# Turning the normed tiles by DMA: a hybrid decoder layer on eight cores, first norm

## The chip, the cores and the metric

The kernel runs on the 8 cores of one Trainium2 chip, each with its own share of the tokens, and no core talks to another. The metric is the device time of the slowest core in microseconds (us). The median of 3 runs before the change is 2012.93 us (2012.18 to 2014.76).

## The reference

The model is one layer: RMS norm, a combined input projection, two kinds of heads, an output projection with a residual, and a SwiGLU feed-forward. Cut to the part that the change touches:

```python
def rms_norm(x, g):
    xf = x.astype(jnp.float32)
    y = xf * lax.rsqrt(jnp.mean(xf * xf, axis=-1, keepdims=True) + NORM_EPS)
    return (y * g.astype(jnp.float32)).astype(x.dtype)

h = rms_norm(x, norm_mix)               # D_MODEL = 2048
proj = h @ w_in                         # 2048 x 5120: [u | q | k | v | g]
u, q, k, v, g = jnp.split(proj, ...)    # u: 1024 columns, input of the S5 heads
s5_out, s5_re, s5_im = s5_mixer(u, ...) # a complex diagonal scan over positions, per group of 16 channels
...                                     # retention heads from q, k, v, g
x = x + jnp.concatenate([s5_out, ret_out], axis=-1) @ w_out
h2 = rms_norm(x, norm_ffn)
gate, up = jnp.split(h2 @ w_ffn_in, 2, axis=-1)
x = x + (jax.nn.silu(gate) * up) @ w_ffn_out
```

## The kernel before

Each core handles 17 tiles of 128 tokens for the first norm and the S5 input u (`NT = 17`; eight of them only feed the states), and 9 of them (`NR = 9`) for the rest of the layer. A matmul contracts over partitions, so the normed tile, which has tokens on its partitions and the 2048 features along them, must be turned: 16 blocks of 128x128.

The first stage is a loop over the tiles t that every engine runs in its own order, held together by semaphores; nothing plans it, the order in the program is the order of work.

- SP (`block.sync`, L308 to L348) issues the loads of x into two buffers `xa`, and the stores of the turned tile into the DRAM tensor `hT_d`, from which later stages read it again. The load of tile t+2 waits until tile t is normed (L320), the store of t-1 waits until it is turned (L323).
- ScalarE squares and sums the tile (`norm_act_head`, L291; the squares themselves are dumped into `hb`, L296), takes the square root (L298), then copies the tile turned before out of PSUM (`turned_out`, L567: two copies of 1024 elements a partition, L573), then copies the projected u with even column block (L582), and on some tiles the turned operator Wop (L595).
- VectorE computes mean and reciprocal and writes the normed tile in bf16 into one of two buffers `hb` (`norm_dve_scale`, L282), casts u with odd column block into uT (L817), and builds the S5 operators Bp and Cop between tiles (L775 to L803), all in one order.
- TensorE turns tile t through PSUM banks 6 and 7 (`turn`, 16 transposes by an identity matrix, L404) and projects u for groups g of three tiles (the last group has two): eight steps `project(g, ct)` of 16 matmuls each (L417), spread over the three tiles that follow (`projected`). Step ct = 0 waits until all tiles of its group are turned (L411). Between them it turns Bp (L439).
- POOL loads the weights of the projection, `wblk`, four blocks that it casts to bf16 on the way.

The turned tiles lie in `ring`, two groups of three (`turned(t)`); a slot may be written again when its store has left (`s_hst`) and the projection of its former group is done (`s_u`). The other names: `n1` holds the semaphores of the first norm; its "tp" counts halves turned in PSUM, "ev" halves copied out, "hb" normed tiles.

When u is complete, the state matmuls of the S5 heads begin (`state_in`, L460), with scan tables and scans on VectorE, and after them the other stages, in order: outputs of S5 beside keys and values of the state tiles (L513), the heads proper (L1186, L1199), the output projection (L1505) and the feed-forward (L1528, L1552). The second norm uses the same helpers with other semaphores and is not changed.

Of the kernel before, what the change touches and what calls it, by code (L numbers as in the profile page):

```python
# [8 lines left out]
BF16 = mybir.dt.bfloat16  # L9
AF = mybir.ActivationFunctionType  # L10
# [3 lines left out]
NT = 17  # L14
# [22 lines left out]
def build():  # L37
    nc = bass.Bass("TRN2", target_bir_lowering=False)
    es = ExitStack()
    with es:  # L40
# [39 lines left out]
        def sem(name):  # L80
            return es.enter_context(nc.semaphore(name))
# [141 lines left out]
        s_hst = [sem("hT%d_out" % i) for i in range(6)]  # L223
        s_wblk = [sem("wblk%d_in" % i) for i in range(4)]
        s_cdve, s_cact, s_ident = sem("coef_dve"), sem("coef_act"), sem("ident_cast")
        n1 = {k: sem("n1_" + k) for k in ("sq", "ms", "sqrt", "rec", "hb", "tp", "ev")}
        s_u, s_uev = sem("u_mm"), [sem("u_ev%d" % i) for i in range(2)]
        s_zero, s_Bq, s_Bp, s_Cop, s_wt, s_wev, s_k, s_kev, s_ops = [sem(x) for x in (
            "ops_zeroed", "Bq_done", "Bp_done", "Cop_done", "W_tr", "W_ev", "K_mm", "K_ev", "ops_steps")]
# [7 lines left out]
        def turned(t):  # L237
            return ring[t // 3 % 2][:, t % 3]
# [34 lines left out]
        def norm_dve_scale(v, t, x_t, hbt, gam_ap, n):  # L273
            v.wait_ge(n["sq"], t + 1)
            v.tensor_scalar(out=small[:, 1:2], in0=small[:, 0:1], scalar1=1.0 / D, scalar2=EPS,
                            op0=ALU.mult, op1=ALU.add).then_inc(n["ms"], 1)
            v.wait_ge(n["sqrt"], t + 1)
            v.reciprocal(out=small[:, 2:3], in_=small[:, 3:4]).then_inc(n["rec"], 1)
            v.wait_ge(n["rec"], t + 1)
            if t >= 2:  # L280
                v.wait_ge(n["tp"], 2 * (t - 1))
            v.scalar_tensor_tensor(out=hbt, in0=x_t, scalar=small[:, 2:3], in1=gam_ap,  # L282
                                   op0=ALU.mult, op1=ALU.mult).then_inc(n["hb"], 1)
# [5 lines left out]
                          ).then_inc(n["ev0"], 1)  # L289

        def norm_act_head(a, t, x_t, hbt, n):  # L291
            if t >= 2:
                a.wait_ge(n["tp"], 2 * (t - 1))
            if t:
                a.wait_ge(n["rec"], t)
            a.activation(out=hbt, in_=x_t, func=AF.Square, accum_out=small[:, 0:1]).then_inc(n["sq"], 1)  # L296
            a.wait_ge(n["ms"], t + 1)
            a.activation(out=small[:, 3:4], in_=small[:, 1:2], func=AF.Sqrt).then_inc(n["sqrt"], 1)  # L298
# [7 lines left out]
        with nc.Block(no_gpsimd_drain=True) as block:  # L306
            @block.sync
            def _(sp):  # L308
                sp.dma_start(out=lam_t[:], in_=lam).then_inc(s_lam, 16)
                sp.dma_start(out=ident_f[:], in_=idn).then_inc(s_id, 16)  # L310
                sp.dma_start(out=xa[0][:], in_=xs[0]).then_inc(s_xa[0], 16)
                sp.dma_start(out=gam[:], in_=g3[0]).then_inc(s_gam, 16)
                sp.dma_start(out=xa[1][:], in_=xs[1]).then_inc(s_xa[1], 16)
                sp.dma_start(out=bst_t[:], in_=bst).then_inc(s_bc, 16)
                sp.dma_start(out=cst_t[:], in_=cst).then_inc(s_bc, 16)
                sp.dma_start(out=dsm_t[:], in_=dsm).then_inc(s_misc, 16)
                sp.dma_start(out=bglu_t[:], in_=bglu).then_inc(s_misc, 16)
                for t in range(NT + 1):
                    if t + 2 < NT:
                        sp.wait_ge(n1["hb"], t + 1)  # L320
                        sp.dma_start(out=xa[t % 2][:], in_=xs[t + 2]).then_inc(s_xa[t % 2], 16)
                    if t:
                        sp.wait_ge(n1["ev"], 2 * t)  # L323
                        sp.dma_start(out=hT_d[t - 1], in_=turned(t - 1)).then_inc(s_hst[(t - 1) % 6], 16)
                sp.wait_ge(s_u, NU)
                sp.wait_ge(s_Cop, 8)
                sp.dma_start(out=cnt_t[:], in_=cnt).then_inc(s_lam, 16)
                sp.dma_start(out=s5i_t[:], in_=s5i).then_inc(s_bc, 16)
                sp.dma_start(out=xkd[:], in_=kdec[:, 0:8, :]).then_inc(s_misc, 16)
                for i in range(6):  # L330
                    sp.wait_ge(s_hst[i], 16 * (3 if i < 5 else 2))
                for n in range(32):
                    if n in (1, 2):
                        sp.wait_ge(s_si, 6 + n)
                    elif n in (3, 4, 5):
                        sp.wait_ge(x_p, n - 2)
                    elif n in (6, 7):
                        sp.wait_ge(s_y, 6)
                    elif n in (18, 19):
                        sp.wait_ge(s_y, 12)  # L340
                    elif n:
                        sp.wait_ge(x_p, n - 1 if n < 18 else n - 3)
                    sp.dma_start(out=hTx[XSLOT[n]][:], in_=hT_d[n % 8]).then_inc(s_hTx[XSLOT[n]], 16)
                    if n >= 3:
                        sp.wait_ge(xd_k, n - 2)
                    sp.dma_start(out=xtab[n % 3][:], in_=rotd[n % 8]).then_inc(s_xtab[n % 3], 16)
                sp.wait_ge(s_wf, 8)
                sp.dma_start(out=s5p_o, in_=s5pf[:]).then_inc(s_fino, 16)  # L348
                sp.dma_start(out=s5s_o, in_=s5i_t[:]).then_inc(s_fino, 16)
                sp.wait_ge(s_fino, 32)  # L350
# [42 lines left out]

            @block.tensor
            def _(pe):
                def turn(t):
                    pe.wait_ge(n1["hb"], t + 1)
                    if t:
                        pe.wait_ge(n1["ev"], 2 * t)
                    for half in range(2):  # L400
                        ptb = ps[6 + half][:].bitcast(BF16)
                        for kk in range(8):
                            k = half * 8 + kk
                            ins = pe.transpose(ptb[:, kk * 128:(kk + 1) * 128], hb[t % 2][:, k * 128:(k + 1) * 128], ident[:])  # L404
                        ins.then_inc(n1["tp"], 1)

                def project(g, ct):
                    m = g * 8 + ct
                    nt = min(3, NT - g * 3)
                    if ct == 0:  # L410
                        pe.wait_ge(n1["ev"], 2 * (g * 3 + nt))  # L411
                    if g == 0 and ct % 2 == 0:
                        pe.wait_ge(s_wblk[ct // 2], 16)
                    if m >= 4:
                        pe.wait_ge(s_uev[m % 2], (m - 4) // 2 + 1)
                    for k in range(16):
                        ins = pe.matmul(ps[m % 4][:, 0:nt * 128], wblk[ct // 2][:, k, ct % 2 * 128:ct % 2 * 128 + 128], ring[g % 2][:, 0:nt, k, :],  # L417
                                        start=(k == 0), stop=(k == 15))
                    ins.then_inc(s_u, 1)

                pe.wait_ge(s_ident, 1)
                for t in range(21):
                    todo = projected(t)
                    if todo:
                        project(*todo[0])
                    if t < NT:
                        turn(t)
                    for g, ct in todo[1:]:
                        project(g, ct)

                    if t - 1 in W_AT:
                        c = W_AT.index(t - 1)
                        pe.wait_ge(s_Bp, c + 1)
                        if c:
                            pe.wait_ge(s_wev, 2 * c)
                        for r in range(2):
                            pt = ps[4 + r][:].bitcast(BF16)
                            for i in range(8):
                                ins = pe.transpose(pt[:, i * 128:(i + 1) * 128],  # L439
                                                   Bp[:, i, r].rearrange("p q c -> p (q c)"), ident[:])  # L440
                            ins.then_inc(s_wt, 1)
# [115 lines left out]
            def _(a):  # L557
# [6 lines left out]
                a.wait_ge(s_cdve, 4)  # L564
                a.activation(out=CS, in_=F1, func=AF.Sin).then_inc(s_cact, 1)

                def turned_out(t):  # L567
                    for half in range(2):
                        a.wait_ge(n1["tp"], 2 * t + half + 1)
                        if t >= 6 and half == 0:  # L570
                            a.wait_ge(s_hst[t % 6], 16 * (t // 6))
                            a.wait_ge(s_u, 8 * (t // 3 - 1))
                        a.activation(out=turned(t)[:, half * 8:half * 8 + 8, :],  # L573
                                     in_=ps[6 + half][:].bitcast(BF16)[:, 0:1024].rearrange("p (k t) -> p k t", k=8),
                                     func=AF.Copy).then_inc(n1["ev"], 1)

                def u_out(step):
                    for g, ct in projected(step):
                        if ct % 2 == 0:
# [4 lines left out]
                for t in range(22):  # L584
                    if t < NT:
                        a.wait_ge(s_xa[t % 2], 16 * (t // 2 + 1))
                        norm_act_head(a, t, xa[t % 2][:], hb[t % 2][:], n1)
                    if 0 < t <= NT:
                        turned_out(t - 1)
                    u_out(t - 1)  # L590
                    if t - 2 in W_AT:
                        ct = W_AT.index(t - 2)
# [1192 lines left out]
```

## Time and profile before

| | |
|---|---|
| median of 3 runs | 2012.93 us |
| the profiled execution | 2011.26 us |
| its span, first to last instruction of the slowest core | 2009.7 us |
| spans of the eight cores | 2004.5 to 2009.7 us |
| TensorE, VectorE, ScalarE, POOL busy | 92%, 42%, 23%, 15% |

The profile is that of one execution on the slowest core. Busy time is that of an engine's own instructions; the time of a matmul has a modelled end, so instructions of TensorE overlap a little. A view by windows gives the busy time of each engine in a stretch of the span, with the granted TensorE clock as a share of full speed and the mean busy share of the 16 DMA engines; that share counts packets in flight and can pass 1. A timeline merges instructions of one line that follow each other. SPq is the sequencer of SP that issues DMAs.

### The profile page before, as it was taken

To read this page: it belongs to the slowest core of one execution; us is meant where nothing else is said; L and a number is where in the kernel's file an instruction comes from. 1 tells how busy PE (TensorE), PEld (TensorE's weight loads), DVE (VectorE), ACT (ScalarE), POOL (GpSimd) and SP (SyncE) were. 2 spreads that over 40 slices of the span, in tenths; PEclk is the share of its full clock that TensorE was granted. 3 is DMA by queue.
4 is the path that set the end of the run, shared out by engine and by line. 5 is a ranking of instruction groups with operands and counts; after the bars stand their busy time and mean duration, and the time that the engine had idled before them with its cause. 6 is when DMAs were issued, how large, how long until landed. Compare 5 with 4: busy or idle time off the path is not lost.

```text
span 2009.7 us, 32396 instructions; the slowest of 8 cores (2004.5 to 2009.7 us)
## 1 busy us (share of the span) xinstructions
PE 1839.9 (92%) x12056; PEld 1007.6 (50%) x12056; DVE 846.0 (42%) x1566; ACT 461.5 (23%) x1090; POOL 291.5 (15%) x293
## 2 busy tenths in 40 slices
PE   1999376989999998899999999999999999999997
PEld 1656243445454554445545545554555455546653
DVE  6688885873455555125151122113211311231127
ACT  3654622323344444013100000000000000000024
POOL 3002101000333422010102200210121012101000
PEclk9999588999999999899999999999999999999999
DMA  9752329793745845771749853993598289809604
GB/s 219 218 155 72 68 69 161 163 217 128 96 58 62 108 82 114 184 81 20 103 48 138 116 67 48 135 119 36 83 128 105 21 111 120 105 1 126 63 22 168
DMA packets 308282, 207.88 MB, mean 103 GB/s; under 512 B 203040, under 2 KB 279200, under 8 KB 304416
## 3 DMA queue, kind: packets, MB, share of 16 engines
q0 software_dynamic: 263200, 111.16, 47.3%
q1 hardware_dynamic: 44928, 94.65, 15.5%
q8 instruction: 99, 1.62, 0.3%
q14 instruction: 55, 0.45, 0.1%
HBM read 289.12 MB, written 27.82 MB: 158 GB/s over the span
## 4 chain that ended last, share of the span: by engine, by line
PE 58%; ACT 0%; issue 0%; DVE 0%; DVEq 0%; ACTq 0%
PE ps L1528 34%; PE ps L1552 17%; PE ps L1505 6%; PE ps L270 0%; PE ps L1541 0%; DVE actT L1593 0%; ACT sil L1643 0%; ACT sqs L1649 0%; DVEq L1450 0%; ACT mixT L302 0%; ACT small L1656 0%; DVE small L1616 0%; DVE small L1619 0%; DVEq L1592 0%; ACTq L1642 0%
## 5 line engine op out<-in xcount | busy, mean ns | idle before, releaser
L1528 PE MATMUL ps<-mixT,wgu 128*128 128x384 bf16 x4224 | 689.0, 326 | 1.5 <-ACT mixT L302 1.3
L1528 PEld LDWEIGHTS ps<-mixT,wgu 128*128 128x128 bf16 x4224 | 413.1, 98 | 275.9 <-issue 1.8
L1552 PE MATMUL ps<-w,actT 128*128 128x512 bf16 x1584 | 342.8, 379 | 9.6 <-DVE actT L1593 9.6
L1593 DVE TENSOR_TENSOR actT<-sil,ps 128x384 bf16<-128x384 f32 x132 | 73.1, 554 | 598.3 <-ACT sil L1643 598.3
L1562 DVE TENSOR_TENSOR xn<-xn,ps 128x512 f32<-128x512 f32 x252 | 171.8, 686 | 261.1 <-PE ps L1552 177.1
L1643 ACT ACTIVATE sil<-ps 128x384 f32<-128x384 f32 x132 | 64.8, 491 | 908.3 <-PE ps L1528 908.3
L1552 PEld LDWEIGHTS ps<-w,actT 128*128 128x128 bf16 x1584 | 154.6, 98 | 197.2 <-issue 11.8
L1479 POOL DMA_DIRECT2D wgu<-w_f x88 | 101.0, 1153 | 596.7 <-PE ps L1528 533.2
L417 PE MATMUL ps<-ring,wblk 128*128 128x384 bf16 (+1 forms) x768 | 127.1, 325 | 16.6 <-ACT ring L573 12.6
L1199 PE MATMUL ps<-wqg,hTo 128*128 128x512 bf16 x576 | 137.4, 382 | 0.0
L513 PE MATMUL ps<-xw,hTx 128*128 128x512 bf16 x512 | 121.1, 392 | 17.8 <-DMA xw<-w_in 13.9
L1505 PE MATMUL ps<-wo,mixT 128*128 128x512 bf16 x576 | 128.2, 385 | 1.0 <-PEq L1119 1.0
L417 PEld LDWEIGHTS ps<-ring,wblk 128*128 128x128 bf16 x768 | 75.4, 100 | 60.8 <-issue 22.9
L1505 PEld LDWEIGHTS ps<-wo,mixT 128*128 128x128 bf16 x576 | 56.6, 99 | 69.7 <-issue 4.9
L513 PEld LDWEIGHTS ps<-xw,hTx 128*128 128x128 bf16 x512 | 48.9, 100 | 78.7 <-issue 26.8
L1199 PEld LDWEIGHTS ps<-wqg,hTo 128*128 128x128 bf16 x576 | 53.6, 98 | 52.5 <-issue 1.6
L1186 PE MATMUL ps<-xw,hTo 128*128 128x512 bf16 x288 | 64.9, 379 | 1.9 <-PEq L1068 1.9
L1186 PE MATMUL ps<-wkv,hTo 128*128 128x512 bf16 x288 | 65.1, 379 | 0.0
L1486 POOL DMA_DIRECT2D w<-w_f x11 | 8.2, 750 | 337.9 <-PE ps L1552 277.2
L404 PE MATMUL ps<-ident,hb 128*128 128x128 bf16 x272 | 20.8, 238 | 37.8 <-DVE hb L282 36.5
L1143 POOL TENSOR_TENSOR gs<-sg,gnw_t 128x256 f32<-128x256 f32 x36 | 30.1, 835 | 135.5 <-ACT sg L1357 135.5
L460 PE MATMUL ps<-uT,Wop 32*128 32x144 bf16 (+1 forms) x1024 | 24.1, 260 | 26.7 <-ACT wzp L608 14.7
(227 smaller groups left out, 1651.4 us busy)
## 6 DMA issues: line engine op xcount, KB each, us to landing
wgu<-w_f POOLq DMA_DIRECT2D x88, 512.0 KB, 9.7
w<-w_f POOLq DMA_DIRECT2D x11, 2048.0 KB, 17.6
xa<-xs SPq DMA_DIRECT2D x17, 1024.0 KB, 8.2
hTx<-hT_d SPq DMA_DIRECT2D x32, 512.0 KB, 6.8
xw<-w_in POOLq DMA_DIRECT2D x20, 512.0 KB, 11.9
xn<-xs SPq DMA_DIRECT2D x9, 1024.0 KB, 10.6
y<-yo SPq DMA_DIRECT2D x18, 512.0 KB, 2.7
hT_d<-ring SPq DMA_DIRECT2D x17, 512.0 KB, 9.0
```

The source lines that it names most:

```text
L417: ins = pe.matmul(ps[m % 4][:, 0:nt * 128], wblk[ct // 2][:, k, ct % 2 * 128:ct % 2 * 128 + 128], ring[g % 2][:, 0:nt, k, :], start=(k == ...
L513: ins = pe.matmul(ps[5 + n % 2][:], hTx[XSLOT[n]][:, k, :], xw[pi][k // 8][:, k % 8, :], start=(k == 0), stop=(k == 15))
L1143: g.tensor_tensor(out=gs[m % 2][:], in0=sg[m % 2][:], in1=gnw_t[:, hp * 256:hp * 256 + 256], op=ALU.mult).then_inc(g_gs, 1)
L1186: ins = pe.matmul(ps[n % 2][:], hTo[:, r, k, :], wkv[hp % 2][k // 8][:, k % 8, :], start=(k == 0), stop=(k == 15))
L1199: ins = pe.matmul(ps[2 + n % 2][:], hTo[:, r, k, :], wqg[hp % 2][half][:, k % 8, :], start=(k == 0), stop=(k == 15))
L1479: g.dma_start(out=wgu[fc % 3][:, :, x, :], in_=w_f1[:, c0:c0 + 128].rearrange("(k p) c -> p k c", p=128)).then_inc(s_wgu[fc % 3], 16)
L1505: ins = pe.matmul(ps[n % 4][:], mixT[:, k, ri * 128:(ri + 1) * 128], wout(hf, k, cb), start=(k == 0), stop=(k == 15))
L1528: ins = pe.matmul(ps[pb + x][:, 0:cn], wgu[fc % 3][:, k, x, :], h2T[:, k, c0:c0 + cn], start=(k == 0), stop=(k == 15))
L1552: ins = pe.matmul(ps[4 + cb][:], actT[k][:, ri * 128:(ri + 1) * 128], w2[k // 4][:, k % 4, cb * 512:(cb + 1) * 512], start=(k == 0), stop= ...
L1562: v.tensor_tensor(out=xn[:, ri, c0:c0 + 512], in0=xn[:, ri, c0:c0 + 512], in1=ps[bank][:], op=ALU.add).then_inc(s_out, 1)
L1593: v.tensor_tensor(out=actT[fi][:, c0:c0 + cn], in0=sil[n % 2][:], in1=ps[(n % 2) * 2 + 1][:, 0:cn], op=ALU.mult).then_inc(s_act, 1)
L1643: a.activation(out=sil[n % 2][:], in_=ps[(n % 2) * 2][:, 0:384], func=AF.Silu).then_inc(s_sil, 1)
```

## The change

The normed tile is no longer turned by TensorE and copied out of PSUM by ScalarE. SP issues 16 transposing DMAs per tile, each turning 128x128 elements of `hb` straight into the tile's slot of `ring`. Two semaphores `s_tr`, one for each `hb` buffer, count their landing (16 each, 256 a tile). ScalarE, before it dumps its squares into `hb` for tile t, waits for the transposes of t-2; TensorE's first step of a group waits for the transposes of its last two tiles; SP's store waits for the tile's transposes. The waits for a free slot of `ring` move from ScalarE to SP. `turn` and `turned_out` are gone.

```diff
--- before.py
+++ after.py
@@ -223,7 +223,8 @@
         s_hst = [sem("hT%d_out" % i) for i in range(6)]
         s_wblk = [sem("wblk%d_in" % i) for i in range(4)]
         s_cdve, s_cact, s_ident = sem("coef_dve"), sem("coef_act"), sem("ident_cast")
-        n1 = {k: sem("n1_" + k) for k in ("sq", "ms", "sqrt", "rec", "hb", "tp", "ev")}
+        n1 = {k: sem("n1_" + k) for k in ("sq", "ms", "sqrt", "rec", "hb")}
+        s_tr = [sem("hb%d_turned" % i) for i in range(2)]
         s_u, s_uev = sem("u_mm"), [sem("u_ev%d" % i) for i in range(2)]
         s_zero, s_Bq, s_Bp, s_Cop, s_wt, s_wev, s_k, s_kev, s_ops = [sem(x) for x in (
             "ops_zeroed", "Bq_done", "Bp_done", "Cop_done", "W_tr", "W_ev", "K_mm", "K_ev", "ops_steps")]
@@ -277,7 +278,7 @@
             v.wait_ge(n["sqrt"], t + 1)
             v.reciprocal(out=small[:, 2:3], in_=small[:, 3:4]).then_inc(n["rec"], 1)
             v.wait_ge(n["rec"], t + 1)
-            if t >= 2:
+            if t >= 2 and n is not n1:
                 v.wait_ge(n["tp"], 2 * (t - 1))
             v.scalar_tensor_tensor(out=hbt, in0=x_t, scalar=small[:, 2:3], in1=gam_ap,
                                    op0=ALU.mult, op1=ALU.mult).then_inc(n["hb"], 1)
@@ -289,7 +290,9 @@
                           ).then_inc(n["ev0"], 1)
 
         def norm_act_head(a, t, x_t, hbt, n):
-            if t >= 2:
+            if t >= 2 and n is n1:
+                a.wait_ge(s_tr[t % 2], 256 * (t // 2))
+            elif t >= 2:
                 a.wait_ge(n["tp"], 2 * (t - 1))
             if t:
                 a.wait_ge(n["rec"], t)
@@ -319,8 +322,16 @@
                     if t + 2 < NT:
                         sp.wait_ge(n1["hb"], t + 1)
                         sp.dma_start(out=xa[t % 2][:], in_=xs[t + 2]).then_inc(s_xa[t % 2], 16)
+                    if t < NT:
+                        sp.wait_ge(n1["hb"], t + 1)
+                        if t >= 6:
+                            sp.wait_ge(s_hst[t % 6], 16 * (t // 6))
+                            sp.wait_ge(s_u, 8 * (t // 3 - 1))
+                        for k in range(16):
+                            sp.dma_start(out=turned(t)[:, k, :], in_=hb[t % 2][:, k * 128:(k + 1) * 128],
+                                         transpose=True).then_inc(s_tr[t % 2], 16)
                     if t:
-                        sp.wait_ge(n1["ev"], 2 * t)
+                        sp.wait_ge(s_tr[(t - 1) % 2], 256 * ((t - 1) // 2 + 1))
                         sp.dma_start(out=hT_d[t - 1], in_=turned(t - 1)).then_inc(s_hst[(t - 1) % 6], 16)
                 sp.wait_ge(s_u, NU)
                 sp.wait_ge(s_Cop, 8)
@@ -393,22 +404,12 @@
 
             @block.tensor
             def _(pe):
-                def turn(t):
-                    pe.wait_ge(n1["hb"], t + 1)
-                    if t:
-                        pe.wait_ge(n1["ev"], 2 * t)
-                    for half in range(2):
-                        ptb = ps[6 + half][:].bitcast(BF16)
-                        for kk in range(8):
-                            k = half * 8 + kk
-                            ins = pe.transpose(ptb[:, kk * 128:(kk + 1) * 128], hb[t % 2][:, k * 128:(k + 1) * 128], ident[:])
-                        ins.then_inc(n1["tp"], 1)
-
                 def project(g, ct):
                     m = g * 8 + ct
                     nt = min(3, NT - g * 3)
                     if ct == 0:
-                        pe.wait_ge(n1["ev"], 2 * (g * 3 + nt))
+                        for t in range(g * 3 + nt - 2, g * 3 + nt):
+                            pe.wait_ge(s_tr[t % 2], 256 * (t // 2 + 1))
                     if g == 0 and ct % 2 == 0:
                         pe.wait_ge(s_wblk[ct // 2], 16)
                     if m >= 4:
@@ -420,12 +421,7 @@
 
                 pe.wait_ge(s_ident, 1)
                 for t in range(21):
-                    todo = projected(t)
-                    if todo:
-                        project(*todo[0])
-                    if t < NT:
-                        turn(t)
-                    for g, ct in todo[1:]:
+                    for g, ct in projected(t):
                         project(g, ct)
 
                     if t - 1 in W_AT:
@@ -564,16 +560,6 @@
                 a.wait_ge(s_cdve, 4)
                 a.activation(out=CS, in_=F1, func=AF.Sin).then_inc(s_cact, 1)
 
-                def turned_out(t):
-                    for half in range(2):
-                        a.wait_ge(n1["tp"], 2 * t + half + 1)
-                        if t >= 6 and half == 0:
-                            a.wait_ge(s_hst[t % 6], 16 * (t // 6))
-                            a.wait_ge(s_u, 8 * (t // 3 - 1))
-                        a.activation(out=turned(t)[:, half * 8:half * 8 + 8, :],
-                                     in_=ps[6 + half][:].bitcast(BF16)[:, 0:1024].rearrange("p (k t) -> p k t", k=8),
-                                     func=AF.Copy).then_inc(n1["ev"], 1)
-
                 def u_out(step):
                     for g, ct in projected(step):
                         if ct % 2 == 0:
@@ -585,8 +571,6 @@
                     if t < NT:
                         a.wait_ge(s_xa[t % 2], 16 * (t // 2 + 1))
                         norm_act_head(a, t, xa[t % 2][:], hb[t % 2][:], n1)
-                    if 0 < t <= NT:
-                        turned_out(t - 1)
                     u_out(t - 1)
                     if t - 2 in W_AT:
                         ct = W_AT.index(t - 2)
```

## Rows read from the trace of the kernel before

**Rows 1.** The first lines of the page: span, and busy time of each engine.
```profile
span 2009.7 us, 32396 instructions; the slowest of 8 cores (2004.5 to 2009.7 us)
...
PE 1839.9 (92%) x12056; PEld 1007.6 (50%) x12056; DVE 846.0 (42%) x1566; ACT 461.5 (23%) x1090; POOL 291.5 (15%) x293
```

**Rows 2.** The windows by stage: busy us of each engine, clock, DMA share, GB/s.
```profile
core 7: us, PE busy (x) PEld busy (x) DVE busy (x) ACT busy (x) POOL busy (x), PEclk, DMA share, GB/s
0.00:80.00 80.00, 34.39 (x266) 23.36 (x267) 50.45 (x114) 36.38 (x48) 16.20 (x11) 1.00 1.04 237
80.00:180.00 100.00, 93.07 (x720) 60.73 (x718) 83.70 (x122) 58.01 (x78) 7.89 (x4) 0.97 0.45 143
...
208.70:260.40 51.70, 18.57 (x512) 13.66 (x513) 44.12 (x70) 31.90 (x87) 3.51 (x4) 0.50 0.42 78
260.40:815.00 554.60, 500.30 (x3816) 256.60 (x3816) 326.26 (x734) 207.32 (x619) 116.79 (x163) 0.96 0.63 113
```

**Rows 3.** The timeline of TensorE: start, duration, line, operation, count [idle before <-releaser].
```profile
23.69 1.86 PE L404 MATMUL ps<-ident,hb 128*128 128x128 bf16 x16 [23.69 <-DVE hb L282]
...
49.09 4.51 PE L417 MATMUL ps<-ring,wblk 128*128 128x384 bf16 x16 [5.69 <-ACT ring L573]
53.44 1.06 PE L404 MATMUL ps<-ident,hb 128*128 128x128 bf16 x16
54.33 5.36 PE L417 MATMUL ps<-ring,wblk 128*128 128x384 bf16 x32
...
187.53 12.39 PE L417 MATMUL ps<-ring,wblk 128*128 128x256 bf16 x112
...
208.68 1.90 PE L460 MATMUL ps<-uT,Wop 32*128 32x128 bf16 x64 [4.95 <-DVE uT L817]
```

**Rows 4.** The timeline of VectorE, the same columns.
```profile
159.74 2.35 DVE L282 SCALAR_TENSOR_TENSOR hb<-xa,small,gam 128x2048 bf16<-128x2048 f32 x1 [0.18 <-DVE small L278]
...
169.33 2.35 DVE L282 SCALAR_TENSOR_TENSOR hb<-xa,small,gam 128x2048 bf16<-128x2048 f32 x1 [0.18 <-DVE small L278]
...
181.70 0.56 DVE L817 CAST uT<-ps 128x384 bf16<-128x384 f32 x1 [3.65 <-PE ps L417]
...
208.00 0.42 DVE L817 CAST uT<-ps 128x256 bf16<-128x256 f32 x1 [0.17 <-DVE Cop L803]
```

**Rows 5.** The groups of instructions between 0 and 208.7 us.
```profile
L573 ACT ACTIVATE ring<-ps 128x1024 bf16<-128x1024 bf16 x34 | 32.9, 1019 | 7.2 <-PE ps L404 7.2
...
L404 PE MATMUL ps<-ident,hb 128*128 128x128 bf16 x272 | 20.8, 238 | 37.8 <-DVE hb L282 36.5 <-ACT ring L573 1.3
```

**Rows 6.** The waits between 47 and 208.7 us: total, times, longest.
```profile
DVE uT L817 <- PE ps L417: 12.5, 5, 4.7
DVE small L275 <- ACT hb L296: 7.5, 3, 4.2
...
ACT hb L296 <- DMA xa<-xs: 3.0, 1, 3.0
```

**Rows 7.** The timeline of SP's queue: start, duration of the issue, DMA.
```profile
3.38 1.09 SPq L314 DMA_DIRECT2D bst_t<-bst  x1
...
143.04 0.33 SPq L321 DMA_DIRECT2D xa<-xs  x1
143.46 0.39 SPq L324 DMA_DIRECT2D hT_d<-ring  x1
```

**Rows 8.** The DMA queues of the page: packets, MB, share of 16 engines' span.
```profile
q0 software_dynamic: 263200, 111.16, 47.3%
q1 hardware_dynamic: 44928, 94.65, 15.5%
```

**Rows 9.** DMA issues between 0 and 180 us: KB each, median us to landing.
```profile
xa<-xs SPq DMA_DIRECT2D x17, 1024.0 KB, 8.2
hT_d<-ring SPq DMA_DIRECT2D x17, 512.0 KB, 9.0
...
lam_t<-lam SPq DMA_DIRECT2D x1, 48.0 KB, 1.9
```

## The prediction

> **What bounds the kernel now.** I began with the first lines of the page: the span of the slowest core is 2009.7 us and TensorE is busy for 92% of it [rows 1]. That share is an average, so I cut the span into stages. The change lies wholly in the first one: 17 token tiles are normed, turned and projected to u, up to 208.7 us. There the table by windows shows TensorE busy 93 of 100 us between 80 and 180 us, and VectorE 84, so both are nearly full; in the first 80 us TensorE has 34 busy us and the DMA engines a share of 1.04, so that time belongs to the loads. Between 208.7 and 260.4 us TensorE is busy for 19 of 52 us and VectorE for 44: the scan tables, a chain on VectorE. From 260.4 to 815 us TensorE is busy 500 of 555 us [rows 2]. No work of the later stages can start before u is there, and their loads are issued by events of those stages, so a shift of the end of the first stage reaches the end of the span nearly one for one.
>
> Inside the stage I read TensorE's timeline. A turn of one tile (16 transposes) takes 1.86 us at the start and 1.06 us later; one projection step (16 matmuls of 384 columns) took 4.51 us at 49.09 us, its first, and two in a row took 5.36 us later, 2.7 us each (the modelled end adds about 0.2 us to a group). The last group has two tiles: seven steps in 12.39 us, 1.77 us each. The stage that follows begins at 208.68 us after 4.95 us of idle time, released by VectorE's cast of u [rows 3]. VectorE's timeline has the same message: hb of tiles 15 and 16 begin at 159.74 and 169.33 us, 9.6 us apart, and the last cast of u begins at 208.00 us, behind a Cop step and not behind TensorE. Its only long idle stretch after 100 us is 3.65 us at 181.70 [rows 4].
>
> **What the change removes.** 272 transposes, 20.8 us busy, from TensorE, and 34 copies of 1.019 us, 32.9 us, from ScalarE [rows 5]. TensorE's part on its own sequence is 17 turns at about 0.9 us (1.06 less the modelled end), 15 us. Little of it was on the path: VectorE's own work sets the 9.6 us between tiles, and nothing is taken from it. What it could win is its idle time: 12.5 us for projections, and 7.5 us for ScalarE's squares, of which 3.0 us are the load of x itself [rows 6]. So at most 12.5 + 7.5 - 3.0 = 17 us, and probably half of it, since the waits before 80 us come back as waits for loads. That is the whole prize: about 8 us, 17 at most.
>
> **What it adds.** 272 DMAs of 128x128 bf16, 32 KB each, 16 to a tile, all from SP's queue. The trace of before shows no transposing DMA. I price it on three resources.
>
> - *SP's issue.* A DMA instruction on SP takes 0.33 to 0.39 us in this stage, and one took 1.09 us (bst_t, behind other transfers in the queue) [rows 7]. Sixteen of them and the x load and the hT store: 16 x 0.33 + 0.33 + 0.39 = 6.0 us to 16 x 1.09 + 0.72 = 18.2 us a tile. At the low end this fits in 9.6 us, at the high end it doubles the tile. A transposing DMA must generate more than a plain one; I take 0.6 us, 10.3 us a tile.
> - *The DMA engines.* A queue's packets cost engine time by number more than by bytes. q0: 47.3% of 16 engines over 2009.7 us for 263200 packets is 57.8 ns for one of 422 bytes; q1: 15.5% for 44928 packets is 111 ns for one of 2107 bytes, 19 GB/s an engine [rows 8]. A turned block has 128 rows of 256 bytes. If each row is a packet priced as q0's, a DMA takes 128 x 57.8 / 16 = 0.46 us of all 16 engines, 7.4 us a tile and 126 us for 17 tiles. By bytes alone at q1's rate it is 32768 / (16 x 19 GB/s) = 0.11 us, 29 us in all. Pieces smaller than a row would cost more. I take 0.46 us: a row of 256 bytes is nearer to the 422 than to the 2107.
> - *Latency.* A small DMA (lam_t, 48 KB) landed in 1.9 us, x in 8.2 us, an hT store in 9.0 us [rows 9]. If each transpose ended before the next began, a tile would take 16 x 1.9 = 30.4 us. SP waits for none of them between issues, so I leave this end to a rival.
>
> **The sum.** The DMA engines' work up to 180 us is now 1.04 x 80 + 0.45 x 100 = 128 us [rows 2]. With the transposes it is 128 + 126 = 254 us, and they cannot be early: the first 80 us are already full, so nothing is hidden there. The last turned tile would land at about 254 us, some 75 us later than now. The last group's projection, 8 x 1.77 = 14 us, can start only then, for it needs tile 16: its end is at 268 us, and a cast of u of 0.4 us follows. VectorE's Cop steps lie ahead of that and are done, as each tile leaves VectorE idle. So the first state matmul starts at 269 us in place of 208.7: +60 us. Late in the stage a tile then takes 7.4 + 0.45 x 9.6 = 11.7 us on the DMA engines, which covers SP's 10.3 us; if SP's issue alone were the bound, the stage would last 24 + 17 x 10.3 + 14 + 1 = 214 us, +5 us. With 18.2 us a tile it would be 24 + 309 + 15 = 348 us, +140 us.
>
> What is queued behind the new waits: SP waits for the transposes of tile t-1 before its hT store, and for that store's slot six tiles on, but the x load of tile t+2 is issued ahead of the transposes of t, so only the load of the next tile is held by them, by 16 issues. In SP's queue the 1 MB of x lies ahead of the transposes of t, so they land after its 8.2 us. ScalarE's square of tile t+2 overwrites hb and now waits for all 16 transposes of t; behind it on ScalarE stand its u copies, and for these TensorE waits, once two banks are full. The loop for two tiles is 8.2 us load, 7.4 us transposes, then square 1.9, small steps 1 and hb 2.35, together 21 us, inside 2 x 11.7. TensorE will idle between groups; its first projection at 49.09 us took 4.51 us in place of 2.7, and if its clock stays at the lower level (the stage 208.7 to 260.4 has a granted clock of 0.50 [rows 2]) a group of eight costs about 40 us against 3 x 11.7 = 35 us a group. That would be up to 10 us more in the last group, and I keep it in the range.
>
> The profiled execution took 2011.26 us beside its span of 2009.7; the median of the runs shown is 2012.93, 1.7 us higher. 2011.3 + 60 = 2071 on the profile's scale, 2073 us on the median's.
>
> **Rivals.** *(A) Each transposing DMA costs 1.1 us or more, by issue or by the path through which it turns the data.* [...] Against it: the plain rows beside it have 0.33 and 0.39 us, and bst_t stood behind a full queue. 18.2 us a tile and more: +140 us, 2153 us. The Trainium skill, VectorE: DVE Perf Modes, The three transpose paths, has 1309 ns for a 128x128 bf16 block by DMA against 390 ns on TensorE, and advises TensorE where PSUM will do; TensorE's 16 here take 1.06 us [rows 3], far less. By that figure, as an estimate, a tile is 21.7 us with the two plain DMAs, the stage ends at 408 us, and the time is 2212 us.
>
> *(B) Faster.* The engines move the turned data at q1's rate, 0.11 us a DMA, and SP issues in 0.33 us: 6.0 us a tile is hidden behind VectorE's 9.6. The time falls by about 8 us, to 2005 us; it decides for this case if issue stays under (9.6 - 0.72) / 16 = 0.55 us and engine time under 0.33 us. For it: the DMA share between 80 and 180 us is only 0.45 [rows 2]. Against it: the first 80 us have no free DMA time. The Trainium skill, Advanced Engine Details and Errata, X-Bar Transpose (TRN2), says such DMAs are as fast as regular ones; by that rule this is the outcome, if the issue keeps pace. No row of before can decide between the two pages.
>
> *(C) Within 0.2%*: gain and a slower start cancel, 2013 us.
>
> *(D) One at a time*: 30.4 us a tile, 24 + 517 + 15 = 556 us, +347 us, 2360 us.
>
> *(E) It doesn't do what it says*: the data are moved element by element, two bytes each. 16384 elements at 57.8 ns over 16 engines are 59 us a DMA, 16 ms in all.
>
> **How the numbers follow.** Forecast 0.42 (its own range 2035 to 2110 us: 0.3 to 0.75 us a DMA), A 0.30, B 0.12, C 0.06, D 0.08, E 0.02. Slower than before by over 0.2% (4 us, about what a measurement of this kernel tells from no change): 0.42 + 0.30 + 0.08 + 0.02 = 0.82; within it 0.06; faster 0.12. The range runs from 2005 us, the middle of B, to 2220 us, +207, where a tile takes (207 + 208.7 - 39) / 17 = 22.2 us and a DMA 1.34 us, a third of the way from A's 1.09 us to D's 1.9; D, E and half of B, 0.16, are left out.
>
> **What would show it.** In the timeline of SP the duration of one transposing issue (0.6 us); between the hb instructions of VectorE 11 to 13 us in place of 9.6; ScalarE's square waiting for DMAs; the DMA share at or near 1 from 0 to about 250 us; the first state matmul at about 269 us, and the stages behind it as long as before. I am wrong if SP's issues fill the time with the DMA engines free (A), if hb stays at 9.6 us apart (B), or if the later stages change in length.

## The result, and the profile after

The changed kernel takes 2221.66 us (median of 4 runs, 2220.53 to 2222.22) against 2013.85 us for the kernel before beside it: a ratio of 1.1031, 95% interval 1.1017 to 1.1045, or 208 us more. The prediction was 2073 us with a range of 2005 to 2220 us. The direction was right, the size was not: the loss is 3.5 times the forecast one and lies just above the range. It is the size of rival A, whose larger figure was 2212 us. Some executions of a kernel have the cores of one die at a lower granted clock and take several per cent longer; all times and ratios here are of the others.

The page of the changed kernel: span, busy time, then the rows of 40 slices (busy share of TensorE, granted TensorE clock, busy share of the DMA engines), and the hardware queue.

```profile
span 2220.7 us, 31921 instructions; the slowest of 8 cores (2204.9 to 2220.7 us)
...
PE 1829.8 (82%) x11674; PEld 995.0 (45%) x11784; DVE 845.1 (38%) x1566; ACT 431.0 (19%) x1056; POOL 290.5 (13%) x293
...
PE   0332544467888999997999999999999999999997
...
PEclk9966777678999999998999999999999999999999
DMA  9332322237794664475727497189549909846804
...
q1 hardware_dynamic: 88448, 103.60, 15.8%
```

Against [rows 1], TensorE's busy time is 10 us shorter and its share has fallen from 92% to 82%: what was added is idle time. The row of TensorE shows where: it stands at 0 to 5 tenths in the first eight slices of 55.5 us, that is up to 444 us, and the granted clock stands at 6 or 7 tenths from the third to the ninth. The DMA row is the first contradiction to my forecast: from the second to the ninth slice it stands at 2 or 3 tenths, where I had it full up to 254 us.

The table by windows of the changed kernel, cut at the events of [rows 2] as far as they go (the first state matmul stands at 419.4 us, and the stage behind that begins at 470.3 us; 1025 us lies 1.7 us ahead of the output projection):

```profile
core 2: us, PE busy (x) PEld busy (x) DVE busy (x) ACT busy (x) POOL busy (x), PEclk, DMA share, GB/s
0.00:80.00 80.00, 0.00 (x0) 0.00 (x0) 33.74 (x90) 13.48 (x19) 16.20 (x11) 1.00 0.95 169
80.00:180.00 100.00, 49.12 (x288) 28.24 (x288) 23.15 (x33) 15.43 (x23) 0.00 (x0) 0.80 0.32 88
180.00:400.00 220.00, 82.32 (x483) 47.33 (x484) 89.77 (x130) 37.09 (x53) 7.89 (x4) 0.67 0.30 87
419.40:470.30 50.90, 17.56 (x512) 12.95 (x513) 44.16 (x70) 31.93 (x87) 3.50 (x4) 0.55 0.44 79
470.30:1025.00 554.70, 497.32 (x3759) 257.23 (x3815) 324.83 (x734) 207.28 (x618) 115.86 (x163) 0.96 0.62 113
1025.00:2220.70 1195.70, 1167.81 (x6507) 636.09 (x6562) 316.41 (x489) 124.24 (x253) 140.08 (x109) 0.99 0.63 90
```

The stage behind the first takes 50.9 us (before 51.7). From its end to the first matmul of the output projection it is 1026.7 - 470.3 = 556.4 us, before 815.2 - 260.4 = 554.8. From the first state matmul to the end it is 2220.7 - 419.4 = 1801.3 us, before 2009.7 - 208.7 = 1801.0 us. So the whole loss, 211 us in these two profiles, lies in the first stage, and a shift there is passed on one for one. Inside it the DMA share is 0.32 between 80 and 180 us, less than the 0.45 of [rows 2], though the transposes have been added: fewer tiles pass in the same time.

SP's queue in the changed kernel, one tile of the steady part, and the last two tiles, which have no load of x beside them:

```profile
334.08 0.38 SPq L324 DMA_DIRECT2D xa<-xs  x1
334.65 20.61 SPq L331 DMA_TRANSPOSE ring<-hb  x16
355.37 0.52 SPq L335 DMA_DIRECT2D hT_d<-ring  x1
356.09 21.04 SPq L331 DMA_TRANSPOSE ring<-hb  x16
377.24 0.52 SPq L335 DMA_DIRECT2D hT_d<-ring  x1
377.96 20.26 SPq L331 DMA_TRANSPOSE ring<-hb  x16
```

SP issues 16 transposing DMAs in 20.3 to 21.0 us, then a store and a load, then the next 16 without a pause. Compare 0.33 and 0.39 us for a plain DMA in [rows 7]. The view of the tile `ring` gives the single instruction (shortest, median, longest in ns) and how long the data take to land, the 17 stores of the tile counted with the 272 transposing DMAs:

```profile
L331 SPq DMA_TRANSPOSE ring<-hb x272: 1099/1234/2227, 24.1 to 397.0; - x136
...
DMA to landing us min/median/max: 2.2/2.4/9.8
```

With the gaps between them it is 1.27 to 1.34 us from one issue to the next. In the median the data have landed 2.4 us after the issue; so about two DMAs are under way at a time, and the engines have little to do. TensorE and VectorE in the changed kernel show who waits:

```profile
90.89 10.70 PE L418 MATMUL ps<-ring,wblk 128*128 128x384 bf16 x48 [90.89 <-DMA ring<-hb]
...
157.32 17.72 PE L418 MATMUL ps<-ring,wblk 128*128 128x384 bf16 x96 [32.23 <-DMA ring<-hb]
...
399.57 16.13 PE L418 MATMUL ps<-ring,wblk 128*128 128x256 bf16 x128 [18.88 <-DMA ring<-hb]
419.41 1.07 PE L456 MATMUL ps<-uT,Wop 32*128 32x128 bf16 x64 [3.71 <-DVE uT L801]
```

```profile
337.52 2.35 DVE L283 SCALAR_TENSOR_TENSOR hb<-xa,small,gam 128x2048 bf16<-128x2048 f32 x1
...
359.48 2.35 DVE L283 SCALAR_TENSOR_TENSOR hb<-xa,small,gam 128x2048 bf16<-128x2048 f32 x1
```

The first group starts at 90.89 us in place of 49.09 [rows 3], the next 66.4 us later, 22.1 us a tile; hb comes every 22.0 us in place of 9.6 [rows 4]. The totals of the waits in the first 450 us:

```profile
ACT hb L299 <- DMA ring<-hb: 248.7, 15, 27.5
PE ps L418 <- DMA ring<-hb: 241.7, 6, 90.9
DVE small L276 <- ACT hb L299: 197.8, 15, 19.7
```

ScalarE's square waits for the transposes of two tiles ago, VectorE for ScalarE, TensorE for the tiles of its group. These three are one chain, and the trace names a DMA as its releaser; the timeline of SP above says what the DMA waited for, its turn to be issued.

### The profile page after: what moved, and what is told of

It is laid out like the page before. It is cut to its first block, busy times and chain, and to the rows that moved or that the text cites. A ratio compares the mean times of both kernels' runs of the same rounds, so it can differ in the third digit from the quotient of the medians.

```text
span 2220.7 us, 31921 instructions; the slowest of 8 cores (2204.9 to 2220.7 us)
## 1 busy us (share of the span) xinstructions
PE 1829.8 (82%) x11674; PEld 995.0 (45%) x11784; DVE 845.1 (38%) x1566; ACT 431.0 (19%) x1056; POOL 290.5 (13%) x293
## 4 chain that ended last, share of the span: by engine, by line
PE 53%; issue 0%; ACT 0%; DVE 0%; DVEq 0%; ACTq 0%
PE ps L1512 31%; PE ps L1536 15%; PE ps L1489 6%; PE ps L271 0%; PE ps L1525 0%; DVE actT L1577 0%; ACT sil L1627 0%; ACT sqs L1633 0%; DVEq L1434 0%; ACT mixT L305 0%; ACT small L1640 0%; DVE small L1600 0%; DVE small L1603 0%; DVEq L1576 0%; ACTq L1626 0%
## 5 line engine op out<-in xcount | busy, mean ns | idle before, releaser
L418 PE MATMUL ps<-ring,wblk 128*128 128x384 bf16 (+1 forms) x768 | 140.8, 351 | 268.6 <-DMA ring<-hb 241.7
L418 PEld LDWEIGHTS ps<-ring,wblk 128*128 128x128 bf16 x768 | 81.1, 107 | 325.5 <-issue 290.7
L299 ACT ACTIVATE hb<-xa 128x2048 bf16<-128x2048 f32 x17 | 32.5, 1909 | 251.2 <-DMA ring<-hb 248.7
L1170 PE MATMUL ps<-wkv,hTo 128*128 128x512 bf16 x280 | 64.3, 379 | 0.4
L374 POOL MEMSET Cop<- 128x2304 bf16 x4 | 7.9, 2014 | 316.2 <-DVE hb L283 316.2
```

The lines of the kernel that those rows point to most:

```text
L1170: ins = pe.matmul(ps[n % 2][:], hTo[:, r, k, :], wkv[hp % 2][k // 8][:, k % 8, :], start=(k == 0), stop=(k == 15))
```

## The experiments

The theory after the traces is I: each transposing DMA holds SP's sequencer for some 1.2 us, whatever it carries, and SP's 22.1 us a tile is the bound. Its rivals: P, the cost goes with the amount of data that one instruction describes; S, any DMA of 128 rows of 256 bytes is that slow; and my own forecast, the DMA engines. A time without an interval is that of one execution. The chips differ by a few microseconds: x1 to x3 stood beside a kernel before of 2017.6 us; x4 to x7 were on a chip on which it takes 2018 to 2023 us (median 2020.6), x8 to x11 on one on which it takes 2018 to 2028 us (median 2022.5).

**One transposing DMA a tile (x1).**

```diff
-                        for k in range(16):
-                            sp.dma_start(out=turned(t)[:, k, :], in_=hb[t % 2][:, k * 128:(k + 1) * 128],
-                                         transpose=True).then_inc(s_tr[t % 2], 16)
+                        sp.dma_start(out=turned(t), in_=hb[t % 2][:],
+                                     transpose=True).then_inc(s_tr[t % 2], 16)
```

> As after, but one transposing DMA turns the whole tile (128x2048 into 16 blocks) in place of 16 DMAs. Theory I, a fixed cost of the instruction on SP (1.27 to 1.34 us each in the trace of after, mean 1.23 busy): 17 instructions in place of 272, SP needs some 1.5 to 3 us a tile, VectorE sets 9.6 us a tile again, 2000 to 2020 us. Theory P, SP's cost grows with the blocks that the instruction has to describe: one instruction lasts about 16 x 1.2 = 20 us, the tile stays at 21 to 22 us, 2205 to 2225 us.

2031.6 us, 14 us above the kernel before beside it and 12 us above the range that I gave for theory I. The same data are turned, and all but these 14 of the 208 us are gone. The view of `ring` in this kernel:

```profile
L330 SPq DMA_TRANSPOSE ring<-hb x17: 1723/6905/14117, 24.1 to 189.0; - x17
```

Two of the 17 in the timeline of SP, and their median time to landing:

```profile
48.38 14.12 SPq L330 DMA_TRANSPOSE ring<-hb  x1
...
188.99 1.72 SPq L330 DMA_TRANSPOSE ring<-hb  x1
```

```profile
ring<-hb SPq DMA_TRANSPOSE x17, 9.1
```

The shortest instruction, the last one, behind the last load of x, takes 1.72 us for 16 blocks; 1.234 us was the price of one. The median of 6.9 us and the 14.1 us at 48.4 us come where the DMA engines are busy, as the windows of this kernel show with shares of 1.12 and 0.93. I read it as SP standing behind a full queue; the trace has no view of the queue itself:

```profile
0.00:80.00 80.00, 13.30 (x84) 8.00 (x85) 41.93 (x102) 19.91 (x27) 16.20 (x11) 1.00 1.12 218
80.00:180.00 100.00, 83.61 (x527) 49.83 (x526) 78.35 (x113) 37.88 (x58) 0.00 (x0) 0.93 0.93 221
```

So theory I holds against P: one instruction with 16 times the data took, in its shortest case, 1.4 times as long. What is left is taken up below.

**The same 272 DMAs as plain copies (x2).** `transpose=True` is left out, so the blocks arrive unturned.

> As after, but the 272 DMAs copy their 128x128 block as it is, without turning it (so what is projected is wrong). If it is the number of DMAs or their shape (128 rows of 256 bytes) that costs, SP still needs 1.2 us each and the time stays above 2200 us. If it is the turning, a copy is issued in 0.33 to 0.5 us as the others of the stage: 6 to 9 us a tile, VectorE's 9.6 us sets the pace, 2005 to 2030 us.

2067.9 us, more than I expected. SP's instruction and the last tiles of its timeline:

```profile
L331 SPq DMA_DIRECT2D ring<-hb x272: 465/586/2488, 24.1 to 235.1; - x136
```

```profile
213.76 9.96 SPq L331 DMA_DIRECT2D ring<-hb  x16
...
224.54 11.12 SPq L331 DMA_DIRECT2D ring<-hb  x16
```

A plain copy holds SP for 0.586 us, half as long, and 16 of them with gaps take 10 to 11 us. That is just over VectorE's 9.6 us, so with the two other DMAs this kernel is bound by SP too, at 10.8 us a tile here and 11.3 to 13.4 us after 80 us where loads of x stand beside it. Of the 208 us, then, 272 plain copies cost 50 too (the slow start included), and some 155 are the price of the turning form of the instruction. S is half right: the number of DMAs costs by itself. The Trainium skill, Advanced Engine Details and Errata, X-Bar Transpose (TRN2), has transposing DMAs as fast as regular ones. For the issue of small ones the trace disagrees: 1.234 us against 0.586.

**Two DMAs of 64 rows for each block (x3).** Each block is turned in two halves of 64 rows, 32 DMAs a tile.

> As after, but each block is turned by two DMAs of 64 rows, 32 a tile. Theory I: 32 x 1.3 + 1 = 43 us a tile, +360 us, about 2580 us. Theory P with no fixed part: each costs half, 0.65 us, 2220 us. With a fixed part of 0.4 us, as a plain DMA has, and the rest by size: 0.4 + 0.45 = 0.85 us each, 28 us a tile, about 2325 us.

2562.8 us, 341 us more than the changed kernel; the forecast of theory I was 2580 us. The instruction in this kernel:

```profile
L332 SPq DMA_TRANSPOSE ring<-hb x544: 1096/1229/2228, 24.1 to 741.3; - x182
```

Half the data, and the same 1.229 us. Between 64 and 128 rows the cost does not depend on the size.

**Four and eight DMAs a tile (x4, x11).** The loop runs in steps of four or two blocks: `for k in range(0, 16, 4)` turns `hb[..., k * 128:(k + 4) * 128]` into `turned(t)[:, k:k + 4, :]`.

> As after, but four transposing DMAs a tile, each turning four blocks. Theory I (a fixed cost on SP of about 1.2 us and 0.03 us a block, from 1.23 us for one block and 1.72 us for sixteen with an empty queue): 1.33 us each when the queue is free, 5.3 us a tile and 0.9 us for the two plain DMAs, under VectorE's 9.6 us, so the time is that of one DMA a tile, 2025 to 2040 us. If the cost were by blocks with the one-DMA kernel hiding it in some other way, the tile would again take 20 us and the time 2200 us.

> As after, but eight transposing DMAs a tile of two blocks each. By the model that the runs so far give (SP is busy 1.26 us with a transposing DMA of two blocks, 0.1 us between two, and 1.3 us a tile for its two plain DMAs with their gaps), a tile takes 8 x 1.36 + 1.3 = 12.2 us, more than VectorE's 9.6, and the stage ends at 24 + 17 x 12.2 + 18 = 249 us in place of 208: 2045 to 2060 us. If SP's cost were small and the DMA engines the bound, the time would be that of four DMAs or of one, 2025 to 2035 us.

2028.3 us with four, 2063.5 us with eight. Four DMAs hide under VectorE's 9.6 us; eight do not, and their steady tile is:

```profile
191.28 0.38 SPq L324 DMA_DIRECT2D xa<-xs  x1
191.89 10.84 SPq L331 DMA_TRANSPOSE ring<-hb  x8
202.84 0.50 SPq L335 DMA_DIRECT2D hT_d<-ring  x1
203.44 0.38 SPq L324 DMA_DIRECT2D xa<-xs  x1
204.01 10.22 SPq L331 DMA_TRANSPOSE ring<-hb  x8
```

One tile takes 12.1 us here (191.89 to 204.01), as the model had it, 12.2; the time came out 3.5 us above the range that I gave. The slow start of the one-DMA kernel (first projection at 68.6 us) is in it too, and one tile's transposes, from 79.4 us, took 13.7 us in place of 10.0 to 11.4; that these two make the 3.5 us isn't shown. By number of instructions a tile, 1, 4, 8, 16 and 32, the times are 2031.6, 2028.3, 2063.5, 2221.7 and 2562.8 us (on chips that differ by some 5 us): flat as long as SP keeps under VectorE, then 16 x 17 x 1.3 = 354 us for the last doubling (measured 341).

**What remains with one DMA a tile (x5, x8, x9).** The first projection starts at 66.70 us on the slowest core, 17.6 us late, and the first state matmul at 226.49 us, 17.8 us late. Between them the tile takes 9.5 us as before. So the remaining loss is made before 67 us. Two theories: Q, the loads of x stand behind the transposes in SP's queue; E, the 16 DMA engines are full there and the transposes are more work. For Q, ScalarE's queue issues the loads of x, and those on SP are gone:

```diff
+            if n is n1 and t and t + 1 < NT:
+                a.wait_ge(n1["hb"], t)
+                a.dma_start(out=xa[(t + 1) % 2][:], in_=xs[t + 1]).then_inc(s_xa[(t + 1) % 2], 16)
```

> One transposing DMA a tile as in x1, but the loads of x for tiles 2 to 16 are issued from ScalarE's queue, between its squares and its square root, so that they no longer stand behind the transposing DMAs in SP's queue. Theory Q (x1 loses its 18 us by the order in SP's queue: the x load of tile 3 was issued at 34.5 us in place of 27.0, and hb of tile 5 came 16 us later): the first projection moves from 66.7 us back to 50 to 55 us and the time falls to 2012 to 2020 us. Theory E (the 16 DMA engines are full in the first 80 us, share 1.12, and the transposes add work there whatever the queue): the first projection stays at 62 us or later, 2025 to 2035 us.

2036.1 us, and the first projection is later still, at 69.0 to 78.7 us over the cores (64.3 to 70.2 us in x1). But this edit doesn't test Q. In ScalarE's order the load of tile t+1 stands behind the square of tile t, and that square waits for transposes; so the loads came later and not earlier. The load of tile 3 on the slowest core of each, in x1 and then in x5:

```profile
34.52 0.51 SPq L324 DMA_DIRECT2D xa<-xs  x1
```

```profile
42.52 0.35 ACTq L302 DMA_DIRECT2D xa<-xs  x1
```

What speaks against Q is the trace of x1. Its waits from 20 to 270 us have this row for ScalarE's square, and none in which the square waits for a load of x:

```profile
ACT hb L299 <- DMA ring<-hb: 49.1, 8, 18.7
```

The squares of tiles 2, 3 and 4 begin at 42.6, 55.5 and 66.6 us, 19 to 21 us behind the issue of their loads, and no load of x in this trace took longer than 14.3 us to land. So they waited for turned tiles to land and not for x. Theory E asks for less DMA work in that stretch, so the third and fourth weight block wait until tile 2 is normed:

```diff
                 for i in range(4):
+                    if i == 2:
+                        g.wait_ge(n1["hb"], 3)
                     g.dma_start(out=wblk[i][:], in_=w_in[:, i * 256:(i + 1) * 256].rearrange(
```

> One transposing DMA a tile as in x1, and POOL issues the third and fourth weight block only when tile 2 is normed. Theory E (what is left of the loss in x1, the first projection at 66.7 us in place of 49, is DMA engine time in a full stretch): with 4 MB less to read before 45 us, x of tiles 2 to 4 and the transposes land earlier and the first projection moves to 50 to 58 us, though the last weight block may then be what is late. If it is instead the latency of a transposing DMA or the sequencer of SP (8 to 14 us an instruction), the first projection stays at 64 us or later.

> The kernel before with the same later weight blocks: the control for x8. Its hb of tiles 2 to 4 come earlier by 3 to 8 us if the DMA engines bound them; the projection then waits for the weight blocks instead. I expect no difference in time beyond 0.3% either way, 0.997 to 1.003.

With one DMA a tile the first projection moves to 57.4 to 63.9 us over the cores, 7 us earlier on average and on four cores (61.0 to 63.9 us) not as early as expected, and the time is 2023.0 us, 0.5 us above the median of the kernel before on that chip. One execution doesn't tell such a difference from none, but most of x1's 14 us are gone. In the kernel before the same edit does not move it (47.8 to 48.6 us) and costs a little: ratio 1.0018, interval 1.0006 to 1.003, since the projection then waits for weights, 9.0 to 14.7 us over the cores. So other traffic on the DMA engines is part of the late start, shown; that it is all of it is not. The queue's share of the engines has the same size: over the first 250 us the hardware queue took

```profile
q1 hardware_dynamic: 41984, 39.09, 65.0%
```

with one transposing DMA a tile, and in the kernel before

```profile
q1 hardware_dynamic: 6624, 30.17, 38.4%
```

The difference is 26.6% of 250 us, 66 us of all 16 engines for 17 tiles, 3.9 us a tile. The four or five tiles that are turned before the first group is complete and while it is projected make 16 to 20 us of it, in a stretch that was full before. This is an estimate: the share counts packets in flight, so it also grows where they crowd.

**Transposing DMAs only from tile 6 (x6), and only from tile 9 (x7).** Earlier tiles are turned by TensorE as before; the later ones by one DMA each.

```diff
-                    if t < NT:
+                    if t < FIRST:
                         turn(t)
...
+                    if FIRST <= t < NT:
...
+                        sp.dma_start(out=turned(t), in_=hb[t % 2][:],
+                                     transpose=True).then_inc(s_tr[t % 2], 16)
```

> Tiles 0 to 5 are turned by TensorE and copied by ScalarE as before; tiles 6 to 16 by one transposing DMA each. Theory E or Q alike, the loss of x1 lies in the first 80 us and is gone: the first projection is back at 49 us. TensorE is freed of 11 turns (10 us) and ScalarE of 22 copies (22 us) in a stretch where VectorE sets 9.6 us a tile and waits little, so 2005 to 2013 us, ratio 0.996 to 1.000. The rival: the DMA engines (share 0.93 between 80 and 180 us in x1) or the landing of a transposing DMA (9.1 us after its issue) hold the groups back, ratio 1.001 to 1.006.

> As the one before, but TensorE turns tiles 0 to 8 and DMAs tiles 9 to 16. If the early stretch still costs something in x6 (the weight blocks land up to 71 us, tile 6 is normed at 73 us), this one is the faster of the two by 1 to 3 us; if not, it gains less than x6. Ratio 0.997 to 1.001.

From tile 6: ratio 0.9994, interval 0.9982 to 1.0005, no difference. The start is restored, the first projection is at 47.9 to 49.0 us on all cores. Yet 11 turns and 22 copies less bring nothing that can be measured: VectorE's hb still come 9.5 us apart (at 159.12 and 168.59 us on core 1). From tile 9 there are two executions, 2017.9 and 2018.6 us, too few for an interval. In the trace of x6 the first state matmul came at 204.6 to 207.3 us on four cores and at 213.1 to 216.2 us on the others. There TensorE waited for the last weight block, before any transposing DMA was issued; core 1 of this kernel:

```profile
78.68 4.24 PE L438 MATMUL ps<-ring,wblk 128*128 128x384 bf16 x16 [8.59 <-DMA wblk<-w_in]
```

**The kernel before once more, on the chip of x8 and x9 (x10).**

> The kernel before, unchanged, for its trace on this chip. In x6 four of eight cores had their last weight block 6 to 9 us later than the others, before any transposing DMA was issued. If that belongs to the chip, some cores of this run show it too (fourth block landing at 69 us or later after its issue, stage end above 212 us); if x6 caused it, all cores stay at 61 to 64 us and 206 to 209 us.

2020.3 us, and the same picture: on five cores TensorE waits 5.4 to 9.4 us for weights and the first state matmul stands at 214.1 to 218.0 us, on the other three 2.0 to 2.5 us and 208.6 to 209.7 us. So late weights come without any transposing DMA. This was not the chip of x6; that they were late on that one too is likely, since the spans of the cores of the kernel before spread over some 20 us there (1999.1 to 2020.8 us in one execution) and over 5 us in the first profile. Between cores of the same kind x6 is 1 to 3.5 us ahead of x10, at most 0.2%, on different chips, and its interval can't tell that from nothing. No version that I ran beats the kernel before beyond its interval.

## Why the prediction was wrong

- *The stage and the shift.* Right: all of the change is in the first stage, and the rest has its old length, 1801 us.
- *What is removed is worth little.* Right in kind: x6 removes two thirds of it without the loss at the start and gains nothing measurable, 1 to 3.5 us by the traces; 8 us was too much.
- *SP's issue, 0.6 us, 10.3 us a tile.* This is the term that failed. The issue of one transposing DMA measured 1.234 us and 1.27 to 1.34 with the gap, and the two plain DMAs take 1.3 us a tile with theirs, not 0.7: 22.1 us. I had bounded it by 0.33 and 1.09 us; the true price lies above my upper bound. The plain copies had 0.586 us: my 0.6 was right for another instruction. From durations of plain DMAs alone no bound followed for one of another kind.
- *The DMA engines, 126 us.* Too dear by two: 66 us in x1. For the changed kernel the queue took 32.0% of 450 us, 144 us, against 38.4% of 250 us, 96 us, in the kernel before: 48 us. In x1 the turned tiles made 41984 - 6624 = 35360 packets, so 66 us of 16 engines are 30 ns for one, against the 57.8 ns that I took over from q0. On this term the forecast rested, and its reasoning (full engines until 254 us) doesn't describe the changed kernel.
- *Which one is the bound.* Wrong by SP's term alone: with 22.1 us a tile SP is done at about 24 + 17 x 22.1 = 400 us, far behind the 254 us of the DMA engines even as I had priced them. With their true price and my 10.3 us for SP the bound would have been SP as well, at 214 us. The clock that I kept in the range mattered little: the 40 us for a group at the lower level are 36 by the 4.51 us that I named, and TensorE waits 19 to 34 us for each group after the first. In x1 and x4, where SP's cost is small, what I described for the start does appear: the first 80 us have no free DMA time, and something like 17 us is lost there.
- *The end of the stage.* I gave 15 us from the last turned tile to the first state matmul. Measured: 419.4 - 399.6 = 19.8 us. The last eight steps took 16.1 us in place of 14.2, and VectorE's Cop steps were not done by then: TensorE waited 3.7 us for a cast of u behind them. In VectorE's order each Cop step stands between two casts of u, which come late as well.
- *Rival A.* It named the right place, SP's sequencer or the path of turning, with the formula 24 + 17 x T + 15. With T = 22.1 and 20 us at the end that gives 419.7 us; the trace has 419.4. Its price of 18.2 us was the top of the rows and so too low. Beside it stood a figure of the Trainium skill, VectorE: DVE Perf Modes, The three transpose paths: 1309 ns for a 128x128 block by DMA. The trace agrees, 1.27 to 1.34 us from issue to issue, and x1 and x3 add what it is a price of: the instruction, not the block. By that figure I had 2212 us, 10 us under the measured time; the chance of 0.30 was small for the only number that was of this instruction.
- *The range.* Its upper end of 2220 us missed by 1.7 us. It came from 22.2 us a tile, which is what was measured: its 1.34 us a DMA is above the mean of 1.30, its 0.7 us for the plain DMAs below the 1.3, and the two cancel by luck. What it lacked is the end of the stage, 15 us in place of 19.8.

## What to carry to other kernels

Count DMA instructions before bytes: here SP paid 1.3 us for each, and 16 small ones a tile bound a stage whose DMA engines were two thirds idle (share 0.32). A transposing DMA of 128x128 held SP for 1.23 us and one of 128x2048 for 1.72 us at best, so turn as much as possible with one, and use it only where the engines that it relieves are the bound. When an operation isn't in the trace, a bound from operations of another kind is no bound.

## What the runs showed of the hardware

- A transposing DMA between two places in SBUF holds SP for 1.23 us with 64 or 128 rows of one block, for 1.72 us with 16 blocks at best in x1, a plain copy of one block for 0.59 us, and the plain DMAs of the kernel before for 0.33 to 0.39 us. Why the turning form is dearer, and why a plain copy of one block is dearer than a load of x, no run here settles.
- The data of one block have landed 2.4 us after the issue in the median; those of a whole tile, turned by one DMA in x1, after 9.1 us in the median, 4.3 us for the last one and up to 20.2 us in the first 80 us.
- Where the DMA engines are busy, the issuing instruction gets longer: with one DMA a tile it took up to 14.1 us on SP in the first 65 us (DMA share 1.12 up to 80 us) and 1.72 us at 189.0 us, when the loads of x were over.
